# First block: products from x times the norm's weight, with the root of the mean square applied to the results

### Which function is being tuned?

```python
def rmsnorm(x, g):
    xf = x.astype(jnp.float32)
    y = xf * lax.rsqrt(jnp.mean(xf * xf, axis=-1, keepdims=True) + RMS_EPS)
    return (y * g.astype(jnp.float32)).astype(x.dtype)

# x: 512 positions x 1024 features
for l in range(2):
    h = rmsnorm(x, norm_mix_pre[l])
    a_in, b_x, b_b, b_c, q, k, v, gate_in = split_cols(h @ w_in[l], IN_SPLITS)
    ...                                    # pooling, convolution, dilated attention, gates
    x = x + rmsnorm(merged @ w_out[l], norm_mix_post[l])
    h = rmsnorm(x, norm_mem_pre[l])
    mem_n = rmsnorm(mem, norm_memkv[l])    # 256 positions
    x = x + rmsnorm(memory_cross_attention(h, mem_n, w_mq[l], w_mkv[l], w_mo[l]), norm_mem_post[l])
    h = rmsnorm(x, norm_ffn_pre[l])
    u = h @ w_up[l]
    ua, ub = u[..., :D_FF], u[..., D_FF:]  # D_FF = 2816
    y = (silu(causal_dwconv(ua, conv_ffn_w[l])) * ub) @ w_down[l]
    x = x + rmsnorm(y, norm_ffn_post[l])
```

### What was edited?

The matmuls that follow a norm read x times the norm's weight, split into high and low (`spread`, `spread_low`). This is made right behind the residual of each pair of blocks. The mean square of x is summed meanwhile on VectorE (`x_squares_summed`) and by one matmul over partitions (`x_statistics`), and its root multiplies the results: VectorE does this to the queries of the memory attention, to the conv half of the feed-forward (twice in each unit) and to the eight outputs of `down`. It also does it to the first six units of a layer (`front_taken`); from the seventh on, the units of a layer use the normed HHI and HLO as before. The other half of the feed-forward is left without its root until after `down`.

`front_three` runs the first three units block by block as x arrives. The feed-forward rotates over four banks. `down` waits for each block of its input by itself. At the start x and the first weights are loaded alternately. Three queries come before the first scores, and one after. The last of the modulation work is moved to earlier places in `down`.

```diff
--- before.py
+++ after.py
+        FRONT = 6
+        FRONT_BANKS = (0, 3, 1, 4, 2, 7)
+        FRONT_HI = place("FRONT_HI", [P, KB, T], F32R, at=ZU + 10 * T)
+        FRONT_LO = place("FRONT_LO", [P, KB, T], F32R, at=ZU + (10 + KB) * T)
...
+        RS_Q = place("RS_Q", [P, T], at=ZU + (C_Q + KB // 2) * T)
+        RS_UP = place("RS_UP", [P, T], at=S0 + SCR_N - 2 * D - T)
...
+            sp.dma_start(PAR[:], params1).then_inc(par_in, 16)
             for j in range(4):
                 sp.dma_start(X[:, 2 * j:2 * j + 2, :], x[:, 2 * j:2 * j + 2, :]).then_inc(x_part[j], 16)
-            sp.dma_start(PAR[:], params1).then_inc(par_in, 16)
-            for s in range(RAW_SLOTS):
-                sp.dma_start(RAW[:, s, :], stream[s, :, :]).then_inc(landed[s], 16)
...
+            def front_three(hi, lo, home):
+                assert m.n["units"] % SLOTS == 0
+                base = [m.at("units", x + 1) for x in range(3)]
+                homes = ((WH[:, 0, :], WL[:, 0, :]), (WH[:, 1, :], WL[:, 1, :]), (home[0][:], home[1][:]))
+                set_in(0)
+                set_in(1)
+                m.add("use0")
+                for k in range(KB + 2):
+                    if k < KB:
+                        m.add("lo")
+                        pe.wait_ge(lo_ready, m.at("lo"))
+                    for x in range(3):
+                        b = k - x
+                        if not 0 <= b < KB:
+                            continue
+                        if b == 0:
+                            pe.wait_ge(split_ready, base[x])
+                        w, o = slice(b * P, (b + 1) * P), bank(FRONT_BANKS[x])
+                        nc.tensor.matmul(o, homes[x][0][:, w], hi[:, b, :], start=b == 0, stop=False, skip_group_check=True)
+                        nc.tensor.matmul(o, homes[x][0][:, w], lo[:, b, :], start=False, stop=False, skip_group_check=True)
+                        last = nc.tensor.matmul(o, homes[x][1][:, w], hi[:, b, :], start=False, stop=b == KB - 1, skip_group_check=True)
+                        if b == KB - 1:
+                            unit_out(last)
+            def x_statistics():
+                m.add("xs")
+                pe.wait_ge(x_summed, m.at("xs"))
+                nc.tensor.matmul(bank(6), ONES[:], ACC[:, 0:T], start=True, stop=True).then_inc(stat_done, 1)
...
-            sum_squares(T, 0)
-            pe.wait_ge(consts_in, 16 * 5)
+            for _ in range(24):
+                nc.tensor.matmul(bank(5, P), ONES[:], ONES[:], start=True, stop=True)
             for l in range(DEPTH):
-                chunk_pair(HHI, HLO, 1)
+                m.add("sq", KB)
+                if l:
+                    keep_clock(16)
+                front_three(FRONT_HI, FRONT_LO, THIRD_MIX)
+                x_statistics()
+                for u in range(3, FRONT):
+                    front_chunk(FRONT_BANKS[u], FRONT_HI, FRONT_LO)
                 if l == 0:
+                    pe.wait_ge(consts_in, 16 * 5)
                     memory_sums()
-                chunk_third(HHI, HLO, THIRD_MIX)
-                chunk(HHI, HLO)
-                with m.loop(pe, (C_V - 4) // 2, units=2, use0=1, use1=1):
+                for slot in range(SLOTS):
+                    ring_chunk(3 * slot, HHI, HLO, 2, slot == 0)
...
-                statistics(T)
                 sets_idle()
                 for c in range(2):
@@ -965,12 +1038,17 @@
                     last.then_inc(vt_done, 1)
                 m.add("vtr", 2)
                 chunk_pair(HHI, HLO)
+                x_statistics()
+                pe.wait_ge(split_ready, m.at("units", 1))
+                pe.wait_ge(vt_ready, m.at("vtr"))
+                m.add("use0")
+                chunk_into(1, HHI, HLO, THIRD_Q[0], THIRD_Q[1])
...
+                values_m(0)
+                scores_m(3)
+                values_m(1)
...
-                sum_squares(T)
-
-                chunk_pair(HHI, HLO, 1)
-                chunk_third(HHI, HLO, THIRD_UP)
-                chunk(HHI, HLO)
-                with m.loop(pe, FF - 2, units=2, use0=1, use1=1):
-                    chunk(HHI, HLO)
-                    chunk(HHI, HLO)
-                m.add("lo", FF)
-                pe.wait_ge(lo_ready, m.at("lo"))
+                m.add("sq", KB)
+                keep_clock(16)
+                front_three(HHI, HLO, THIRD_UP)
+                x_statistics()
+                front_chunk(FRONT_BANKS[3], HHI, HLO)
+                with m.loop(pe, FF // 2 - 1, units=4, use0=2, use1=2):
+                    for bk in FRONT_BANKS[:4]:
+                        ring_chunk(bk, HHI, HLO, 1)
...
+                def down(p, behind):
+                    pe.wait_ge(taken[p], m.at(f"use{p}", 1 - behind))
+                    m.add(f"use{p}")
+                    for k in range(FF):
+                        if k % KB == 0:
+                            slot = unit_in()
+                        if behind and p == 0:
+                            m.add("lo")
+                            pe.wait_ge(lo_ready, m.at("lo"))
+                        last = products(bank(3 * p), slot, k % KB, FHI[:, k, :], FLO[:, k, :], k == 0, k == FF - 1)
+                        if k % KB == KB - 1 or k == FF - 1:
+                            unit_out(last)
...
+            def spread(k, hi, gain):
+                m.add("x")
+                act.wait_ge(x_ready, m.at("x"))
+                A(hi[:, k, :], X[:, k, :], ACT.Identity, scale=gain).then_inc(hi_ready, 1)
+                x_square(k)
+            def x_square(k):
+                A(XSQ[:, k, :], X[:, k, :], ACT.Square, scale=D ** -0.5).then_inc(sq_ready, 1)
...
+            def spread_low(k, hi, lo, gain):
+                for b in (k, k + 1):
+                    m.add("hi")
+                    dve.wait_ge(hi_ready, m.at("hi"))
+                    STT(lo[:, b, :], X[:, b, :], gain(b), hi[:, b, :].bitcast(F32), ALU.mult, ALU.subtract).then_inc(lo_ready, 1)
+            def residual_spread(gain, hi, lo, next_gain, between=None):
+                for k in range(0, KB, 2):
+                    for b in (k, k + 1):
+                        STT(Y[:, b, :], Y[:, b, :], par(gain + b), RS[:, 0:T], ALU.mult, ALU.mult)
+                    dve.drain()
+                    for b in (k, k + 1):
+                        TT(X[:, b, :], X[:, b, :], Y[:, b, :], ALU.add).then_inc(x_ready, 1)
+                    if k:
+                        spread_low(k - 2, hi, lo, next_gain)
+                    if between is not None:
+                        between()
+                dve.drain()
+                spread_low(KB - 2, hi, lo, next_gain)
+            def x_squares_summed():
+                for k in (0, 4):
+                    m.add("sq", 4)
+                    dve.wait_ge(sq_ready, m.at("sq"))
+                    TT(XSQ[:, k:k + 2, :], XSQ[:, k:k + 2, :], XSQ[:, k + 2:k + 4, :], ALU.add)
+                dve.drain()
+                TT(XSQ[:, 0:2, :], XSQ[:, 0:2, :], XSQ[:, 4:6, :], ALU.add)
+                dve.drain()
+                TT(ACC[:, 0:T], XSQ[:, 0, :], XSQ[:, 1, :], ALU.add).then_inc(x_summed, 1)
...
+                def front_taken(c):
+                    dve.wait_ge(units_done, m.at("units", c + 1))
+                    TT(U[:, c, :], bank(FRONT_BANKS[c]), RS[:, 0:T], ALU.mult).then_inc(taken[c % 2], 1)
+                def in_between(k):
+                    if k == 3 or k == 6:
+                        split_low()
+                    if k == 4:
+                        front_taken(0)
+                norm_apply(G_MIX, in_between)
...
+                def query(h):
+                    m.add("units")
+                    dve.wait_ge(units_done, m.at("units"))
+                    STT(QM[:, h, :], bank((0, 3, 1, 3)[h]), P ** -0.5, RS_Q[:], ALU.mult, ALU.mult).then_inc(taken[h % 2], 1)
...
-                def hidden_units(j, b, split=True):
-
+                def hidden_units(j, b, splits=2):
+                    m.add("units")
+                    dve.wait_ge(units_done, m.at("units"))
+                    ua = bank(b)
+                    TT(UA[:, 0, 8:8 + T], ua, RS_UP[:], ALU.mult)
+                    STT(FC[:, 0, :], ua, PL[:, bass.ds(j + C_CONVF + 2 * FF, 1)], RS_UP[:], ALU.mult, ALU.mult).then_inc(taken[0], 1)
...
-                        for _ in range(1 + (part == 0 and (k < MOD_LAYER - FF - DOWN_UNITS * KB or k == KB - 1))):
+                        for _ in range(1 + (part == 0 and k < 4) - (part == 1 and k == KB - 1)):
                             for v in range(2):
                                 modulation(slice(u, u + 1), v, u % 2)
                             u += 1
-                    add_squares(k, T, y_arrived)
+                    if k == KB - 1:
+                        assert u == MOD_LAYER, u
+                        dve.drain()
+                        nc.vector.tensor_copy(MOD[:, l * MOD_LAYER:(l + 1) * MOD_LAYER, :], MODL[:])
+                    m.add("units", DOWN_UNITS)
```

(170 more changed lines are left out.)

82 lines of the change are left out of this document (41 added, 41 removed).

### Where does the old version spend its time?

The page is one execution under the profiler, slowest core; times in us unless marked ns, Lnnn a source line. Parts: engine busy times, 40 slices in busy tenths (PEclk is TensorE's granted clock), DMA queues, the critical chain, the costliest instruction groups (busy, mean ns, idle before and its releaser), DMA issues.

```text
span 3719.3 us, 51612 instructions
## 1 busy us (share of the span) xinstructions
PE 3563.9 (96%) x19116; PEld 2928.7 (79%) x19116; DVE 2009.1 (54%) x3303; ACT 1440.0 (39%) x2245; POOL 241.7 (6%) x384
## 2 busy tenths in 40 slices
PE   8999999999999999999999988999999998899998
PEld 6788877887787887688778776788888877678886
DVE  5634457777764445577784466543233544644445
ACT  3344354332324534533233356432122334743222
POOL 0000000001000000000000052000000002610000
PEclk9999999999999999999999999999999999999999
DMA  4222223446322233144551102111111121112222
GB/s 140 90 74 96 92 90 107 143 141 199 117 96 78 73 108 110 64 148 140 197 161 51 52 1 43 51 51 62 62 62 62 57 74 51 31 52 79 96 96 85
DMA packets 113077, 333.24 MB, mean 90 GB/s; under 512 B 32792, under 2 KB 33688, under 8 KB 112408
## 3 DMA queue, kind: packets, MB, share of 16 engines
q1 hardware_dynamic: 74112, 265.23, 21.4%
q0 software_dynamic: 14400, 52.44, 4.3%
q10 hardware_dynamic: 24408, 13.46, 1.7%
HBM read 328.99 MB, written 6.00 MB: 90 GB/s over the span
## 4 chain that ended last, share of the span: by engine, by line
PE 85%; DVE 6%; ACT 5%; issue 2%; DVEq 1%; POOL 0%; DMA 0%; ACTq 0%; POOLq 0%; SPq 0%
PE PS L671 14%; PE PS L673 14%; PE PS L672 14%; PE PS L1093 10%; PE PS L1094 10%; PE PS L1096 10%; PE PS L1350 1%; PE PS L758 1%; PE PS L1156 1%; PE PS L1158 1%; PE PS L1157 1%; PE PS L823 1%; DVE WL L2343 1%; ACT PB L2010 1%; ACT FULL_P L2010 1%
## 5 line engine op out<-in xcount | busy, mean ns | idle before, releaser
L2343 DVE TENSOR_TENSOR WL<-RAW,WH 128x1024 fp32r<-128x1024 f32 x476 | 582.4, 1224 | 556.4 <-ACT WH L1601 552.9
L1601 ACT ACTIVATE WH<-RAW 128x1024 fp32r<-128x1024 f32 x476 | 502.3, 1056 | 605.3 <-PE PS L1096 307.1
L671 PE MATMUL PS<-HHI,WH 128*128 128x512 f32 x1600 | 633.9, 396 | 7.4 <-DVE HLO L2380 5.3
L673 PE MATMUL PS<-HHI,WL 128*128 128x512 f32 x1600 | 628.2, 393 | 0.0
L672 PE MATMUL PS<-HLO,WH 128*128 128x512 f32 x1600 | 626.3, 391 | 0.0
L1093 PE MATMUL PS<-H2HI,WH 128*128 128x512 f32 (+1 forms) x1192 | 422.0, 354 | 6.1 <-DVE WL L2343 4.4
L1094 PE MATMUL PS<-H2LO,WH 128*128 128x512 f32 (+1 forms) x1192 | 401.5, 353 | 0.0
L671 PEld LDWEIGHTS PS<-HHI,WH 128*128 128x128 f32 x1600 | 300.6, 188 | 84.6 <-issue 11.0
L672 PEld LDWEIGHTS PS<-HLO,WH 128*128 128x128 f32 x1600 | 300.6, 188 | 65.6 <-issue 1.0
L673 PEld LDWEIGHTS PS<-HHI,WL 128*128 128x128 f32 x1600 | 300.6, 188 | 64.4
L1096 PE MATMUL PS<-H2HI,WL 128*128 128x512 f32 (+1 forms) x1192 | 349.1, 352 | 0.0
(11 more groups left out here) (425 smaller groups left out, 6021.6 us busy)
## 6 DMA issues: line engine op xcount, KB each, us to landing
RAW<-in_stream SPq DMA_DIRECT2D x494, 512.0 KB, 3.2
MODW<-in_modw POOLq DMA_DIRECT2D x96, 512.0 KB, 3.7
bias_rows<-in_rpb ACTq DMA_DIRECT2D x8, 476.2 KB, 6.7
X<-in_x SPq DMA_DIRECT2D x4, 512.0 KB, 5.5
MEM<-in_mem ACTq DMA_DIRECT2D x2, 1024.0 KB, 4.8
CROW<-in_crow POOLq DMA_DIRECT2D x4, 512.0 KB, 4.7
BIAS<-bias_rows ACTq DMA_DIRECT2D x8, 224.0 KB, 4.7
GRID<-bias_rows ACTq DMA_DIRECT2D x8, 224.0 KB, 4.6
```

Of the source, the lines that this page charges most:

```text
L671: nc.tensor.matmul(out, WH[:, slot, b * P:(b + 1) * P], hi, start=start, stop=False)
L673: return nc.tensor.matmul(out, WL[:, slot, b * P:(b + 1) * P], hi, start=False, stop=stop)
L1601: A(WH[:, d, :] if home is None else home[0][:], RAW[:, s, :], ACT.Copy).then_inc(high_split, 1)
L2343: TT(low_at, RAW[:, s, :], high_at.bitcast(F32), ALU.subtract).then_inc(split_ready, 1)
```

### How fast was the old version?

| what | before |
|---|---|
| median of three runs | 3717.93 us |
| profiled execution, its own time | 3721.08 us |
| profiled execution, span | 3719.3 us |
| TensorE matmul (PE) busy | 3563.9 us, 96% |
| weight load (PEld) busy | 2928.7 us, 79% |
| VectorE (DVE) busy | 2009.1 us, 54% |
| ScalarE (ACT) busy | 1440.0 us, 39% |
| chain that ended last | PE 85%, DVE 6%, ACT 5%, issue 2% |

### What was predicted before the run?

TensorE was taken to set the pace except at the norms, where it waits for the residual chain. Gains of 30, 8, 14, 11 and 3 us sum to 66, less 5 makes 61: 3657 us, range 3640 to 3685.

### What happened to the run time?

New time over old: 1.0113, so slower.

The median went from 3717.81 us to 3760.38 us (3759.07 to 3761.35): a ratio of 1.0113, 95% interval 1.0096 to 1.0131. The kernel became slower by about 43 us, where 61 us less had been forecast.

What follows compares the result with a forecast made beforehand.

Steps and rivals of the forecast that it cites:

- The load of VectorE in the feed-forward: Feed-forward steps: VectorE, busy 8.2 us of each 11.0 us step, gets about 1 us more from copies, and that fits.
- strongest way to the slower side: Feed-forward: VectorE's serial work makes the step 12.8 us, 44 times, costing about 79 us, near 3736 us; chance of slower 0.05.
- The start of the layers: Kernel start: the front runs as x lands, 14 us; layer 1's start: units follow x's arrivals, 10 us.
- The entry of the feed-forward, 10 us: Ahead of each feed-forward: three units follow the residual's arrivals, ending near 599.5 instead of 610, 10 us each time.
- took off 5 us: Wait ahead of the first low part: 5 us subtracted for half clock, where only 16 small matmuls stand.
- Down's entry, 5.5 us each: Entry of down: the 8 us window at clock 0.68 goes with the wait before it, about 5.5 us, twice: 11.
- The tail of the modulation work, 3 us: Ahead of the last statistics: the modulation tail gives 3 us.
- The memory attention, 4 us each: Memory part: 5.3 us before the first query product go, with pacing about 7; net 4 us, twice: 8.
- The price of the missing query: Memory part: one query fewer covers the softmax, put at 3 us, taking the gain from about 7 to 4 us net.

### Why was the prediction wrong?

**The main cause.** The change is slower because VectorE now does both the multiplications by the root, which free TensorE's banks, and the low parts of the weights, in an order that lets TensorE run dry. Changing that order alone, with the same work, took the kernel from 3760.4 to 3711.4 us, below the 3717.8 of before. Moving one VectorE reduction in each feed-forward step was worth 34 us alone (3726.7 us), and moving four weight splits between the pooling steps at the head of each layer 17 (3743.1 us); both together 49.

**The load of VectorE in the feed-forward.** The prediction held that VectorE, busy 8.2 us of each 11.0 us step, could take about 1 us more without lengthening the step. This is the step that failed, and of the steps that a run measured it costs most. It compared amounts of work. What set the step was a closed loop: the root applied to one result frees a bank; TensorE fills it in 5.5 us; that lets ScalarE make the high part of a weight unit; VectorE makes the low part and a modulation reduction before it takes the next result. The reduction had the same place in the kernel before, but there ScalarE freed the bank, and VectorE sat idle for 1.7 us behind the reduction. One such turn took 12.07 us, the mean step 11.81 us against 10.99 before, with VectorE idle 2.2 us inside the turn. With the reduction put into that idle time the step was 10.99 us again, although VectorE was then busier (161 of 200 us against 150). The amount did fit; the order did not. The prediction named a longer step as its strongest way to the slower side (12.8 us, 3736 us) and gave it a chance of 0.05. The direction was right and the step too long. The time came out above 3736 us although the step was shorter, because the gains that were set against it were missing too. The chance was far too small for a loop that had not been traced.

The Trainium skill, "Perfetto Trace Analysis", section Optimization Strategy, says that consistent bubbles on the engine that should be saturated can mean that there is not enough SBUF or PSUM for the next tile. The trace agrees in so far as each gap ended when VectorE released a PSUM bank (19.8 us in 40 waits). Four banks were enough once they were released in time.

**The start of the layers.** The forecast counted 14 us at the start and 10 us at layer 1's start, from the entry alone, with no products before 24 us in the kernel before. The first product stood there at 22.88 us and came at 11.43 us with the change:

```profile
22.88 0.47 PE L671 MATMUL PS<-HHI,WH 128*128 128x512 f32 x1 [1.21 <-DVE HLO L2380]
```

Both terms were too large: when TensorE could have begun its ninth unit it was 8.4 us ahead in layer 0 (63.6 against 72.05 us) and 7.5 us in layer 1. There it had used up the eight units that were split ahead, and the ninth was split only behind all the pooling work: 15.5 us of wait in layer 0 and 11.4 us in layer 1. The mixing parts became 9.3 and 5.6 us longer. With the splits put back between the pooling steps the kernel took 3743.1 us. The prediction never followed the split calls past the entry: a count of units ahead changed, and the calls that compare with it did nothing any more. Even with both orders changed, a wait of 4.55 us for a split at the thirteenth unit left TensorE only 3.0 us ahead one unit later in layer 0 (96.50 against 99.51 us).

**The entry of the feed-forward, 10 us.** Right in mechanism, too large. From the root of the memory part's result to the fourth unit it took 35.5 us before and 28.6 us after, so the entry gave 6.9 us. Two things were mis-sized. The first low part came 4.4 us after the small matmuls had ended, and the granted clock then showed half speed, 0.50 from 594 to 598 us. The forecast took off 5 us for this at three such entries; with the clock held at full speed, the first three units took 2.4 us less at the one entry that was read. And the products of the three units, not the arrival of x, set the end: VectorE had the sum of squares by 607.8 us, TensorE reached it at 612.9. Three times as many small matmuls kept the clock at full speed and won nothing, because they ended 2.4 us too late; a number between the two was not tried. The Trainium skill, "TensorE: Matmul & The Clock Gate", section What's actually happening, has the idle engine at half of 2.4 GHz. The trace agrees: matmuls of 512 columns start 0.43 us apart behind that wait, and 0.23 us apart later.

**Down's entry, 5.5 us each.** The wait for the last block of down's input (3.5 us) did go, as forecast. In its place stood a wait of 5.1 us for the split of down's third unit, and half clock behind it (0.62 in the 8 us from 870). With that split made one step earlier, on top of both changes of order, the kernel took 3705.0 us instead of 3711.4. The forecast looked at the input of down and not at its weights. It also counted the low clock of layer 0's entry twice. In layer 1 of the kernel before, behind a wait of the same length, the granted clock was 1.00:

```profile
1803.00:1811.00 8.00, 8.00 (x37) 6.55 (x36) 1.86 (x5) 1.06 (x1) 0.53 (x1) 1.00 0.53 209
```

**The tail of the modulation work, 3 us.** The last sum of squares waited for VectorE for 2.24 and 1.98 us before, and for 0.45 us in both layers after, 3.3 us less in all. So the size was about right; no run tests this term alone.

**The memory attention, 4 us each.** The first query product stands 30.4 us after the root instead of 35.1, so 4.7 of the 5.3 us forecast for the entry are there. When three queries and the scores of two heads were done, the changed kernel was 6.1 us ahead. At the first product of the output projection (73.3 us after the root against 73.7) all but 0.4 us of it was gone: three queries now stand ahead of the scores, only one is left to cover the softmax, and TensorE waits 2.3 and 1.2 us for VectorE and ScalarE there. The price of the missing query was put at 3 us and was nearly 6. This was read from the two traces and not tested by a run.

Put together, the forecast of 3657 us lay 103 us below the 3760.4 measured. The two orders make 49 of these. The other 54 are gains at entries that were counted and did not reach the end: with both orders changed, 6 of the 61 us were left (3711.4 against 3717.8 us). In the traces most of them were handed to the next wait, mostly one for VectorE.

### What carries over to other kernels?

When work moves to an engine that also prepares the inputs of the bottleneck, comparing its busy share with the step is not enough. Follow one turn: what does the bottleneck wait for, what must that engine have done before, and which of that waits for the bottleneck again. An engine that is busy 75% of the time, with an idle gap inside such a turn, was the limit here, and moving unrelated work into the gap won the whole step back (11.81 to 10.99 us). When a change alters how many units are prepared ahead, look at every place that compares with that count.

### What was unexpected of the hardware?

Small matmuls that hold the clock are not free when there are too many: 48 of them kept the granted clock at 1.00 where 16 let it fall to 0.52, and the kernel took the same time, 3712.0 against 3711.4 us. The half clock behind a wait of 4.4 us cost 2.4 us over the next three units. And waits of the same length did not always have the same effect: behind 3.51 us in layer 0 of the kernel before, the granted clock was 0.68 over 8 us, behind 3.50 us in layer 1 it was 1.00.
